# Half of the fourth GLU group moved into the quarters of the first modulation

**Profile.** One profiled execution on the slowest core, in us unless ns is written; L12 is line 12 of the kernel. 1 busy time (PEld: TensorE's weight loads), 2 busy tenths in 40 slices (PEclk: granted clock), 3 DMA queues, 4 the chain that ended last, 5 costly groups with the idle time before them and its releaser, 6 DMA issues.

```text
span 2180.9 us, 38452 instructions
## 1 busy us (share of the span) xinstructions
PE 2141.8 (98%) x15246; PEld 1938.5 (89%) x15246; DVE 1133.1 (52%) x2088; ACT 958.5 (44%) x1045; POOL 1662.2 (76%) x676
## 2 busy tenths in 40 slices
PE   7999999999999999999989999999999999999999
PEld 4799999987789988888989999998788998888899
DVE  2149883856555545545463875665666445331010
ACT  3344444473334544444354443436533354444442
POOL 2578687767665999998868885876767579898876
PEclk9999999999999999999999999999999999999999
DMA  9976445445543799898955663554445358966654
GB/s 392 417 272 219 157 162 178 155 145 179 164 150 117 253 361 328 307 345 313 386 181 195 206 204 127 175 165 151 161 162 165 127 190 320 334 210 199 235 180 153
DMA packets 123586, 481.96 MB, mean 221 GB/s; under 512 B 13588, under 2 KB 17972, under 8 KB 110772
## 3 DMA queue, kind: packets, MB, share of 16 engines
q1 hardware_dynamic: 123284, 479.85, 63.0%
q10 hardware_dynamic: 160, 0.13, 0.0%
HBM read 473.49 MB, written 6.31 MB: 220 GB/s over the span
## 4 chain that ended last, share of the span: by engine, by line
PE 52%; POOL 25%; issue 17%; DVE 3%; ACT 1%; DVEq 1%; POOLq 0%; ACTq 0%
POOL wl L558 25%; PE ps L957 17%; PE ps L959 16%; PE ps L958 16%; DVE score L1678 1%; PE ps L1358 0%; ACT wh L579 0%; PE ps L1409 0%; PE ps L1365 0%; POOLq L557 0%; PE ps L1346 0%; PE ps L1157 0%; PE ps L1292 0%; ACTq L754 0%; PE ps L1281 0%
## 5 line engine op out<-in xcount | busy, mean ns | idle before, releaser
L558 POOL TENSOR_TENSOR wl<-raw,wh 128x1024 fp32r<-128x1024 f32 x672 | 1662.0, 2487 | 505.7 <-ACT wh L579 504.1
L579 ACT CAST wh<-raw 128x1024 fp32r<-128x1024 f32 x672 | 704.2, 1050 | 1117.6 <-PE ps L959 877.4
L957 PE MATMUL ps<-ah,wh 128*128 128x256 f32 x3008 | 864.8, 287 | 8.0 <-issue 5.3
L958 PE MATMUL ps<-al,wh 128*128 128x256 f32 x3008 | 853.2, 284 | 0.0
L959 PE MATMUL ps<-ah,wl 128*128 128x256 f32 x3008 | 852.9, 284 | 0.0
L957 PEld LDWEIGHTS ps<-ah,wh 128*128 128x128 f32 x3008 | 579.4, 193 | 17.6 <-issue 15.7
L958 PEld LDWEIGHTS ps<-al,wh 128*128 128x128 f32 x3008 | 579.6, 193 | 3.9 <-issue 3.6
L959 PEld LDWEIGHTS ps<-ah,wl 128*128 128x128 f32 x3008 | 579.2, 193 | 0.0
L957 PE MATMUL ps<-wh,ah 128*128 128x512 f32 (+1 forms) x832 | 319.6, 384 | 0.9 <-POOL wl L558 0.9
L958 PE MATMUL ps<-wl,ah 128*128 128x512 f32 (+1 forms) x832 | 317.1, 381 | 0.0
L959 PE MATMUL ps<-wh,al 128*128 128x512 f32 (+1 forms) x832 | 317.1, 381 | 0.0
(11 more groups left out here) (281 smaller groups left out, 1612.6 us busy)
## 6 DMA issues: line engine op xcount, KB each, us to landing
raw<-w_piece SPq DMA_DIRECT2D x672, 512.0 KB, 3.5
modw<-w_ada SPq DMA_DIRECT2D x64, 1024.0 KB, 7.3
adaw<-w_first SPq DMA_DIRECT2D x32, 1024.0 KB, 13.3
gbias<-b_gate SPq DMA_DIRECT2D x24, 256.0 KB, 4.3
xs<-xt SPq DMA_DIRECT2D x2, 2048.0 KB, 10.5
skew<-stage SPq DMA_DIRECT2D x8, 256.0 KB, 4.9
bias<-skew SPq DMA_DIRECT2D x2, 1024.0 KB, 8.9
gcb<-grow SPq DMA_DIRECT2D x8, 256.0 KB, 3.7
```

Source lines behind the costliest of these rows:

```text
L558: nc.gpsimd.tensor_tensor(wl[:, s], raw[:, s], wh[:, s].bitcast(F32), ALU.subtract).then_inc(sem("w_split"), 1)
L579: A.copy(wh[:, s], raw[:, s]).then_inc(sem("w_rounded"), 1)
L957: M.matmul(o, lh, rh, start=start, stop=False, skip_group_check=True)
L958: M.matmul(o, lh, rr, start=False, stop=False, skip_group_check=True)
```

**Old kernel.**

| what | before |
|---|---|
| median of three runs | 2183.55 us |
| profiled execution, its own time | 2182.73 us |
| span in the trace | 2180.9 us |
| granted TensorE clock, mean | 0.994 |
| TensorE busy | 2141.8 us (98%) |
| GpSimd busy | 1662.2 us (76%) |
| VectorE busy | 1133.1 us (52%) |
| ScalarE busy | 958.5 us (44%) |
| transfers | 481.96 MB, mean 221 GB/s |

**Task.**

```python
cond = jax.nn.silu(c)
for layer in range(DEPTH):
    shift, scale, gate = jnp.split((cond @ w_ada[layer] + b_ada[layer])[:, None, :], 3, axis=-1)
    h = rms_norm(x, norm_g[layer]) * (1.0 + scale) + shift
    (qkv_a, z_a, beta_raw, alpha_raw, glu_in, z_b, q_c, k_c, v_c, z_c,
     q_i, k_i, w_i, gate_raw) = split_columns(h @ w_in[layer])
    ...
    a_half, b_half = jnp.split(glu_in, 2, axis=-1)
    u = causal_depthwise_conv(a_half * jax.nn.sigmoid(b_half), conv_b_w[layer]) + conv_b_b[layer]
    ...
    x = x + gate * (merged @ w_out[layer])
```

**Patch.** The fourth GLU group is stored on the host in two halves of 256 columns: its pieces 0 to 3 are the first half, four tiles of the input each, and 4 to 7 the second. One piece of the first half joins each quarter, between the second and the third group; the second half's four pieces follow after the last quarter. The half in step accumulates in bank 6, so the totals of the modulation, the full input that VectorE writes for the split, and the turned totals now all lie in bank 7. Of the parameters only the first 64 columns of layer 0 come with the early loads, the rest after piece 23. The rows of the bias are stored after all 32 GLU pieces, not after 24. ScalarE loads the table of its tanh ahead of the quarters, and `glu_moved`, which lets the convolution begin, is raised when pieces 0 to 27 are multiplied (before: 0 to 23).

```diff
-        PIECES_BEHIND = {7: (0, 1), 8: (2,), 9: (3,), 10: (4,), 11: (5,)}
+        PIECES_BEHIND = {7: (0, 1), 8: (2,), 9: (3,), 10: (4,), 11: (5,), 12: (6,)}
...
-                    sp.dma_start(par[:], params).then_inc(sem("par_landed"), 16)
+                    sp.dma_start(par[:, 0, 0:4 * KT], params[:, 0, 0:4 * KT]).then_inc(sem("par_landed"), 16)
...
-                    chunks = [(g, j) for q in range(4) for g in range(3) for j in range(2 * q, 2 * q + 2)]
+                    chunks = [piece for q in range(4) for piece in (
+                        (0, 2 * q), (0, 2 * q + 1), (1, 2 * q), (1, 2 * q + 1), (3, q), (2, 2 * q), (2, 2 * q + 1))]
+                    chunks += [(3, 4 + q) for q in range(4)]
...
-                                    chunk(6 * ((n - at) // 8) + i)
-                    for i in range(20, 24):
+                                    chunk(7 * ((n - at) // 8) + i)
+                    chunk(23)
+                    sp.dma_start(par[:, 0, 4 * KT:], params[:, 0, 4 * KT:]).then_inc(sem("par_landed"), 16)
+                    sp.dma_start(par[:, 1], params[:, 1]).then_inc(sem("par_landed"), 16)
+                    for i in range(24, 32):
                         chunk(i)
                     masks_load()
                     sp.wait_ge(sem("bias_row"), 2)
                     for h in range(HEADS):
                         sp.dma_start(skew[h], stage[h // 6][:, h % 6, :]).then_inc(sem("skew_stored"), 16)
-                    hc += 24
-                    group("glu", 3, hc)
-                    hc += G_IN
+                    hc += 4 * G_IN
...
             root_mean(0)
+            tanh_half(craw[:, 0:1], epsb[:, 0:1])
...
                     for q in range(4):
-                        rounds(hc, 2, hc % RING)
+                        rounds(7 * q, 2, 7 * q % RING)
                         h_high(q)
-                        rounds(hc + 2, 4, (hc + 2) % RING)
-                        hc += 6
-                    act.wait_ge(sem("w_used"), hc)
+                        rounds(7 * q + 2, 5 if q < 3 else 4, (7 * q + 2) % RING)
+                    act.wait_ge(sem("w_used"), 23 + RING)
                     A.copy(glt[:], pairv(0)).then_inc(gemm_free[0], 1)
-                    rounds(hc, 2)
-                    act.wait_ge(sem("w_used"), hc + 2)
+                    rounds(27, 2, 3)
+                    act.wait_ge(sem("w_used"), 25 + RING)
                     tanh_half(pairv(1), pairv(1)).then_inc(sem("glt_ready"), 1)
-                    rounds(hc + 2, 2, 2)
-                    act.wait_ge(sem("w_used"), hc + RING)
+                    rounds(29, 3, 1)
+                    act.wait_ge(sem("w_used"), 28 + RING)
                     A.copy(glt1[:], pairv(2)).then_inc(sem("glu_moved"), 1)
...
+                    def half_piece(j, half, q):
+
+                        pe.wait_ge(sem("w_split"), j + 1)
+                        high, low = (w[:, j % RING].rearrange("p k g -> p (k g)") for w in (wh, wl))
+                        for kt in range(4 * q, 4 * q + 4):
+                            for c in range(2):
+                                cols = slice((kt - 4 * q) * T + c * P, (kt - 4 * q) * T + (c + 1) * P)
+                                mm = three(ps[:, 6 + half, c * T:(c + 1) * T], (high[:, cols], low[:, cols]),
+                                           (ah[:, kt], al[:, kt]), kt == KT - 1, kt == 0 and c == 0)
+                        mm.then_inc(sem("w_used"), 1)
...
                     for q in range(4):
-                        ahead = {1: (0, 1, 2), 2: (3, 4), 3: (5, 6, 7)} if q < 3 else {}
-                        for i in range(4):
-                            first_piece(q, i)
+                        ahead = {1: (0, 1, 2), 2: (3,), 3: (4,), 4: (5, 6, 7)} if q < 3 else {}
+                        for i in range(5):
+                            if i < 4:
+                                first_piece(q, i)
+                            else:
+                                half_piece(hc + 4, 0, q)
                             for n in ahead.get(i, ()):
                                 ada_piece(8 * (q + 1) + n)
+                        hc += 1
                         first_piece(q, 4, 0, 1)
...
-                    part_gemm(hc, 3, H, 0, KT, G_IN)
-                    hc += G_IN
+                    for q in range(4):
+                        half_piece(hc + q, 1, q)
+                    hc += 4
...
-                        V.tensor_scalar(ps[:, 6 + n % 2, (kt % 2) * T:(kt % 2 + 1) * T], merged[:, kt],
+                        V.tensor_scalar(ps[:, 7, (kt % 2) * T:(kt % 2 + 1) * T], merged[:, kt],
...
                 glu(0)
                 if layer == 0:
+                    dve.wait_ge(sem("par_landed"), 48)
                     dve.wait_ge(sem("glu_moved"), 1)
                 conv_b(0, 0, CONV_EARLY)
```

More of the change, by code:

```diff
@@ L634, in _ @@
                     for q in range(4):
-                        rounds(hc, 2, hc % RING)
+                        rounds(7 * q, 2, 7 * q % RING)
                         h_high(q)
-                        rounds(hc + 2, 4, (hc + 2) % RING)
-                        hc += 6
-                    act.wait_ge(sem("w_used"), hc)
+                        rounds(7 * q + 2, 5 if q < 3 else 4, (7 * q + 2) % RING)
+                    act.wait_ge(sem("w_used"), 23 + RING)
                     A.copy(glt[:], pairv(0)).then_inc(gemm_free[0], 1)
-                    rounds(hc, 2)
-                    act.wait_ge(sem("w_used"), hc + 2)
+                    rounds(27, 2, 3)
+                    act.wait_ge(sem("w_used"), 25 + RING)
                     tanh_half(pairv(1), pairv(1)).then_inc(sem("glt_ready"), 1)
-                    rounds(hc + 2, 2, 2)
-                    act.wait_ge(sem("w_used"), hc + RING)
+                    rounds(29, 3, 1)
+                    act.wait_ge(sem("w_used"), 28 + RING)
                     A.copy(glt1[:], pairv(2)).then_inc(sem("glu_moved"), 1)
-                    rounds(hc + RING, G_IN)
-                    hc += RING + G_IN
+                    hc += 4 * G_IN
+                    rounds(hc, RING)
+                    hc += RING
                     act.wait_ge(sem("w_used"), hc)
@@ L675, in _ @@
                         act.wait_ge(sem("hT_ready"), G_IN * L1)
+                    if n == 0 and layer == 0:
+                        act.wait_ge(sem("par_landed"), 48)
                     if n < 2:
@@ L1059, in ada_turn @@
                 for c in range(2):
-                    mm = M.matmul(pb[2][:, 8 * q + 4 * c:8 * q + 4 * c + 4], adarow[:, c * P:(c + 1) * P],
+                    mm = M.matmul(pb[3][:, T + 4 * c:T + 4 * c + 4], adarow[:, c * P:(c + 1) * P],
                                   ident[:, 0:P:32], start=True, stop=True)
@@ L1521, in quarter_mods @@
                 part = slice(4 * q, 4 * q + 4)
-                scale_ps = pb[2][:, 32:36]
+                scale_ps = pb[3][:, T + 8:T + 12]
                 dve.wait_ge(sem("ada_turned"), q + 1)
@@ L1526, in quarter_mods @@
                     dst = mods[:, at:at + 4] if n == SHIFT else scale_ps
-                    turned = pb[2][:, 8 * q:8 * q + 8].rearrange("p (c n h) -> p n h c", n=2, h=2)[:, n]
+                    turned = pb[3][:, T:T + 8].rearrange("p (c n h) -> p n h c", n=2, h=2)[:, n]
                     last = V.tensor_tensor(dst.rearrange("p (h c) -> p h c", c=2), turned,
@@ L1554, in h_low @@
                     dve.wait_ge(sem("hh_ready"), n + 1)
-                    V.tensor_tensor(al[:, pair], ps[:, 6 + n % 2, :].rearrange("p (c t) -> p c t", t=T),
+                    V.tensor_tensor(al[:, pair], ps[:, 7, :].rearrange("p (c t) -> p c t", t=T),
                                     ah[:, pair].bitcast(F32), ALU.subtract).then_inc(sem("hT_ready"), 1)
+                    V.drain()
                 def shifted_low(n):
@@ L2160 @@
     w_piece = np.ascontiguousarray(np.concatenate(blocks, axis=1))
+    halved = w_piece[0, 3 * G_IN:4 * G_IN].reshape(4, HK, P, HK, 2, T).transpose(4, 0, 2, 1, 3, 5)
+    w_piece[0, 3 * G_IN:4 * G_IN] = halved.reshape(G_IN, P, HK * GW)
     first = f(w_ada)[0, :, :2 * D].reshape(KT // 2, 2, P, 2, 4, GW).transpose(4, 0, 2, 1, 3, 5)
```

**Effect.** About level: a run takes 0.15% more time than it did.

| what | before | after |
|---|---|---|
| median of 16 runs each | 2185.80 us (2181.27 to 2187.97) | 2188.44 us (2185.53 to 2190.47) |
| ratio to before, 95% interval | | 1.0015 [1.0008, 1.0022] |
| profiled execution, its own time | 2182.73 us | 2186.63 us |
| span in the trace | 2180.9 us | 2184.8 us |
| granted TensorE clock, mean | 0.994 | 0.992 |

A forecast was written before the change was run, and what follows sets the result against it. Transfers bound the kernel up to about 116 us, then dense TensorE, with the convolution's chain setting the sums. Sums 1.4 us later plus 1 us for the clock led to 2185.9 us, range 2179.5 to 2189.5.

The forecast's parts named there:

- The last modulation load: In the quarters: this load lands some 2.6 us later at 417 GB/s, or 3.3 us if TensorE sets the pace.
- The GLU groups: Behind the last modulation load TensorE has 11 pieces left, not 14, so these groups end 5 to 6 us sooner.
- The convolution's start: On VectorE, after the third group frees its PSUM banks: some 4.5 us later, near 148 us.
- VectorE then runs without a gap to the end: From the convolution's start to the end of its second half, 257.66 plus 1.66 us; TensorE's sums wait for this.
- The slack of 3.1 us: Between the convolution's end and TensorE's sums, which began at 262.43 us before the change: 3.1 us.
- A pause can also cost clock: TensorE idle about 7 us around the sums: an estimated 1 us added, citing clock 0.72 at the layer boundary.
- the later sums: TensorE's sums over the squares of q and k in layer 0 begin near 264 us, 1.4 us later than before.

**Why the prediction was right, and which term was mis-sized.**

The forecast was a small loss: 2185.9 us against 2183.55, a step of 2.4 us. Measured were 2.6 us more by the medians, ratio 1.0015 [1.0008, 1.0022]. The time itself, 2188.44 us, lies 2.5 us above the forecast, because the forecast started from the median of three runs; over 16 runs the kernel before has 2185.80 us.

**The main cause.** The change makes TensorE about 5.3 us earlier and the convolution on VectorE 4.9 us later, and the sums over the squares of q and k need both. TensorE therefore stands idle for 5.48 us ahead of the sums, and restarts at half clock. The wait uses up what the quarters gained: with matmuls whose sums nobody reads put into it, so that only the idleness went, the ratio was 1.0002 [0.9993, 1.0011]. The half clock behind it makes the loss. With the idle time removed (third group ahead of the half piece, sums two tiles later) the same change was 0.26% faster than before, ratio 0.9974 [0.9963, 0.9985]; the kernel before with its sums moved in the same way stayed at 0.9997 [0.9988, 1.0006]. From 1.0015 to 0.9974 it is 0.41%, 9.0 us. The trace's parts agree: 5.48 us of waiting and 3.87 us less from the sums to the index scores, the product that stands three tiles of the input behind them (14.22 us after the change, 10.35 us without the wait), make 9.35 us.

**The quarters, as forecast.** The last modulation load was expected 2.6 us later if transfers set the pace and 3.3 us later if TensorE did; its totals were copied 3.36 us later (119.93 against 116.57 us). (Three pieces less the 0.43 MB of parameters that the trace shows moved make 2.7 us at 417 GB/s, not 2.6.) A quarter takes 28.8 us (119.93 - 91.16) where it took 27.5 (116.57 - 89.08). Transfers were already at 417 GB/s and stayed at 415; what the change used up was TensorE's idle time, which between 80 and 100 us went from 1.50 us to zero. The GLU groups were expected to end 5 to 6 us sooner, and TensorE came to the turn ahead of the sums 5.28 us sooner.

**The convolution's start, as forecast.** The third group, whose PSUM banks the convolution needs, ends one piece of the last quarter later (2.88 us), and a table load of ScalarE no longer stands before its copy (1.28 us back). Expected were some 4.5 us, near 148 us; it began at 148.56 us, 4.90 us later. Moving the third group ahead of the half piece brought it to 145.25 us and the sums with it, 3.34 us earlier. This shows that the chain binds.

**The end of the convolution, a little off.** The step "VectorE then runs without a gap to the end" took its length from one execution in which the split of the small weights lasted 3.22 us. After the change it lasted 1.63 us, so the sums began at 262.79 us and not near 264, 0.36 us later than before and not 1.4. This isn't the work of the change: in the kernel before with only the sums moved, the split took 1.62 us. The slack of 3.1 us that the forecast counted on was thus that of one execution.

**The clock, the mis-sized term.** "A pause can also cost clock" was right, and "I add an estimated 1 us" too small. The estimate took the layer boundary for a model, where dense matmuls follow the pause. It was small even for that. In the kernel before, TensorE restarted there after 5.30 us, as the timeline shows, and the clock of 0.93 in the window from 1130 us on means 0.50 for about 1.4 of its 10 us (the last three numbers of a window are clock, DMA share and GB/s):

```profile
1126.31 0.55 PE L957 MATMUL ps<-ah,wh 128*128 128x256 f32 x1 [5.30 <-issue]
```

```profile
1130.00:1140.00 10.00, 10.00 (x81) 10.00 (x79) 7.52 (x19) 6.47 (x11) 2.26 (x1) 0.93 0.15 62
```

Some 5 us of matmuls at half clock are an estimated 2.5 us lost. Ahead of the index scores the sums follow the pause, 32 matmuls of a single column, and the clock did not rise while they ran: 6.99 us for them and not 3.66, and 14.22 us to the index scores and not 8.86, a loss of 5.36 us. The granted clock in windows of the kernel after, and then of the kernel with the third group ahead of the half piece, whose wait is 2.58 us:

```profile
263.00:267.00 4.00, 4.00 (x20) 4.00 (x20) 0.72 (x6) 0.00 (x0) 0.00 (x0) 0.50 0.00 0
267.00:271.00 4.00, 4.00 (x17) 3.46 (x16) 0.00 (x0) 0.00 (x0) 0.00 (x0) 0.50 0.00 0
271.00:275.00 4.00, 4.00 (x21) 3.51 (x20) 2.38 (x2) 3.19 (x7) 0.00 (x0) 0.62 0.00 0
```

```profile
260.00:264.00 4.00, 4.00 (x21) 4.00 (x20) 0.47 (x4) 0.00 (x0) 0.00 (x0) 0.50 0.00 0
264.00:268.00 4.00, 4.00 (x14) 2.97 (x14) 0.00 (x0) 0.00 (x0) 0.00 (x0) 0.50 0.00 0
```

0.50 is 1.2 GHz, the lower of two levels. With TensorE kept busy by 42 unread matmuls during the wait, the sums took 3.73 us again and the ratio came to 1.0002 [0.9993, 1.0011], 2.8 us below that of the change, with some 2.5 us to either side. The 5.36 us are measured against a trace in which the clock did not fall at all. In ten passages from the sums to the index scores without a wait (six traces, both layers) the mean is 10.43 us, and against that the wait cost 3.8 us. So the term was some 3 to 4 us, where 1 was put. The Trainium skill, page "TensorE: Matmul & The Clock Gate", section "HAM oscillation — how this bites in real kernels", says that a wait between bursts of matmuls can make the next burst start at the lower clock; the trace agrees, with 0.50 behind waits of 5.48 and 2.58 us.

**Why the total still came out.** The forecast was 1.4 us for the later sums and 1 us for the clock. By the ratios it is 0.4 us with the wait filled (1.0002) and 2.8 us for the clock behind the idle wait, together 3.3 us, where the medians give 2.6. Two errors of opposite sign, 1.0 us too much and 1.8 us too little, nearly cancel, so the nearness of 2.4 and 2.6 us is partly luck: path and sign were argued rightly, two sizes were not. The pair of traces shows more scatter than that: there the index scores of layer 0 are 5.72 us late, and layer 1 differs by 3.20 us the other way, since the kernel before lost clock at the same sums and the kernel after did not. About 1 us more of delay arises between the index scores of layer 0 and the sums of layer 1; 0.7 us of it are two waits of TensorE for GpSimd's subtraction (0.3 and 0.4 us) that the trace before doesn't have, and why they arise is open.

**What to carry to other kernels.**

Filling TensorE's idle time in a stage limited by transfers pays only if whatever the other engines need from that stage does not come later; here the piece that was put in stood ahead of the group that releases the convolution, and TensorE gave the gain back at the next point where the two meet. Before such a move, note the slack at that meeting point, in more than one trace (here 3.1 us in the one read); put the added work behind whatever releases the other chain; and move the meeting point later on the engine that would wait. Here the second of these cut the wait from 5.48 to 2.58 us, and with the third as well it was gone and the gain of 0.26% was there. Where an idle moment can't be avoided, look at what runs directly after it: here 32 matmuls of one column ran through their whole stretch at the lower clock (6.99 and 6.76 us, not 3.66).

**What the runs showed of the hardware that was not expected.**

The clock also falls with no idle time ahead, at these sums of single columns or just behind them, in most executions and not in all. In layer 1, where no TensorE wait stands before the sums in either kernel, these windows are first of the kernel before and then of the kernel after, around the same sums:

```profile
1320.00:1326.00 6.00, 6.00 (x39) 5.72 (x38) 0.90 (x6) 1.28 (x1) 0.00 (x0) 0.70 0.05 12
1326.00:1332.00 6.00, 6.00 (x36) 5.25 (x34) 3.71 (x3) 4.58 (x9) 0.00 (x0) 0.73 0.00 0
```

```profile
1327.00:1332.00 5.00, 5.00 (x42) 4.52 (x41) 0.90 (x6) 1.40 (x2) 0.00 (x0) 1.00 0.05 13
1332.00:1338.00 6.00, 6.00 (x58) 5.75 (x57) 5.22 (x6) 5.77 (x10) 1.01 (x1) 1.00 0.01 3
```

The distance from the sums to the index scores was 12.07 us in the one and 8.87 us in the other. In layer 0 of the kernel before with the sums later it was 11.98 us, and 8.86 us in the kernel before. Of the ten passages without a wait in the six traces, three took 8.86 or 8.87 us, four 10.35 to 10.43 us, and three 11.98 to 12.07 us; behind the waits of 5.48 and 2.58 us it was 14.22 and 13.77 us. A single pair of traces can therefore differ by some 3 us for no reason that lies in the change. At half clock one of these matmuls takes 218 ns (6.99 us for 32), at full clock 114 ns (3.66 us).

The split of the small weights on VectorE, which reads two SBUF tensors, took 3.22 us in the kernel before, where it began in the middle of a subtraction on GpSimd, and 1.62 to 1.66 us in the other five traces, where it began in the last 0.2 us of one. The timelines of GpSimd, first before and then after (VectorE's split began at 228.46 and 233.43 us):

```profile
227.78 2.42 POOL L558 TENSOR_TENSOR wl<-raw,wh 128x1024 fp32r<-128x1024 f32 x1 [0.48 <-ACT wh L579]
```

```profile
231.14 2.40 POOL L561 TENSOR_TENSOR wl<-raw,wh 128x1024 fp32r<-128x1024 f32 x1 [0.47 <-ACT wh L582]
234.02 3.30 POOL L561 TENSOR_TENSOR wl<-raw,wh 128x1024 fp32r<-128x1024 f32 x1 [0.48 <-ACT wh L582]
```

Before, GpSimd was at work until 230.20 us, and VectorE's split ended 1.48 us after that, at 231.68. After, VectorE began when GpSimd's subtraction was nearly over, and the next one, begun during the split, took 3.30 us where 2.40 is usual. The subtraction that began during the split was as long in all six traces (3.27 to 3.36 us). The Trainium skill, page "SBUF — State Buffer", section "Who interferes with whom", says that a VectorE instruction with two SBUF inputs contends with a GpSimd instruction that reads SBUF, and that the port pair they share is an exclusive lock; the trace agrees: VectorE's split was 1.59 us longer before (3.22 - 1.63) and ended only after GpSimd's subtraction, and GpSimd's next subtraction was 0.90 us longer after (3.30 - 2.40).
